# Moving weight splits, a table load and query conversions within the mixer of a two-block transformer kernel

## The edit

It moves work within each engine's program and leaves out none. ScalarE: the Exp table load comes later, the split of the chunk `Q2 + 1 + 3` and the conversion of the pooled rows come before the conversions of the queries, the second query unit is scaled after the first is converted, one tap moves into the head loop, the split of `WO2_POOL + 3` moves from head 4 to head 1, and the splits of `PW2 + 3` and `WO2_CONV + 3` stand ahead of the Sqrt load and the squares of the mixer's output. VectorE: the remainder of `G2_IN + 3` comes before the first index rotation, the second query rotation one round later, the first query remainder after the selection, and the remainder of `WO2_CONV + 3` before the norm.

```diff
--- before.py
+++ after.py
@@ -477,7 +477,7 @@
             part_1 += [("rope", hp)] + ([("o", hp - 1)] if hp else [])
         part_1 += [("pt0", PAIRS - 1), ("pt1", PAIRS - 1), ("o", PAIRS - 1)]
         part_1 += [("merged", b) for b in range(NB)] + ["p"]
-        part_2 = ["poolw", "kit", ("qit", 0), ("qit", 1), ("qit", 2), ("qit", 3), "v", "kd", "kt", ("qt", 0), "pooly", ("qt", 1)]
+        part_2 = ["poolw", "kit", ("qit", 0), ("qit", 1), ("qit", 2), ("qit", 3), "v", "kd", "kt", "pooly", ("qt", 0), ("qt", 1)]
         part_2 += [("pt", 0), "pool"] + [("pt", hd) for hd in range(1, 6)] + ["ota", ("pt", 6), ("pt", 7), "otb", "ly", "pw", "p"]
         part_hi = Signal(semaphore("part_hi"), part_1, part_2)
 
@@ -1135,18 +1135,20 @@
                     make_std(here, "pre", row=1)
                 some_taps(2)
                 next_hi(here, Q2)
-                preload(ACT.Exp)
                 rows_of(("q", 0), "q0", 0)
                 act.wait_ge(*unit_ready.at(here, U2["kt"]))
                 act.activation(ka[0:64, 0, 0:2, :], bank2(U2["kt"])[0:64, :, :], ACT.Copy)
                 act.activation(kb[64:128, 0, 0:2, :], bank2(U2["kt"])[64:128, :, :], ACT.Copy).then_inc(part_hi.event(here, "kt"), 1)
                 some_taps(2)
-                hi_of_unit(here, U2["qt", 0], ("qt", 0), qh[:, 0:2, :], bank2(U2["qt", 0]))
-                rows_of(("q", 1), "q1", 1)
+                next_hi(here, Q2 + 1)
+                preload(ACT.Exp)
                 act.wait_ge(*pooled.at(here, 0))
                 act.activation(pyh, py, ACT.Copy).then_inc(part_hi.event(here, "pooly"), 1)
-                hi_of_unit(here, U2["qt", 1], ("qt", 1), qh[:, 2:4, :], bank2(U2["qt", 1]))
-                some_taps(2)
+                some_taps(1)
+                for i in range(2):
+                    if i:
+                        rows_of(("q", 1), "q1", 1)
+                    hi_of_unit(here, U2["qt", i], ("qt", i), qh[:, 2 * i:2 * i + 2, :], bank2(U2["qt", i]))
 
                 def exps(hd):
                     act.wait_ge(*vec_out.at(here, ("max", hd)))
@@ -1174,15 +1176,13 @@
                     if hd:
                         output(hd - 1)
                     if hd == 0:
-                        some_taps(1)
+                        some_taps(2)
                         for k in range(2):
                             act.wait_ge(*unit_ready.at(here, U2["poolw", k]))
                             last = act.activation(xh[:, 6 + k, :], bank(U2["poolw", k])[:, 0:T], ACT.Copy,
                                                   scale=column(here, V2_PS + k))
                         last.then_inc(part_hi.event(here, "pool"), 1)
-                    if hd == 2:
-                        next_hi(here, Q2 + 1)
-                    if hd == 4:
+                    if hd == 1:
                         next_hi(here, WO2_POOL)
                     if 0 < hd < 6:
                         some_taps(1)
@@ -1206,22 +1206,21 @@
                 last.then_inc(act_out.event(here, "lsilu"), 1)
                 act.wait_ge(*act_out.at(here, "lsilu"))
                 act.activation(lyh, ln_s, ACT.Copy).then_inc(part_hi.event(here, "ly"), 1)
-                preload(ACT.Sqrt)
                 next_hi(here, WO2_LOW)
                 hi_of_unit(here, U2["pw"], "pw", xh[:, 4:6, :], bank2(U2["pw"]))
                 next_hi(here, WO2_HIGH)
+                next_hi(here, PW2)
+                next_hi(here, WO2_CONV)
+                preload(ACT.Sqrt)
                 for b in range(NB):
                     act.wait_ge(*acc_done.at(here, b))
                     act.activation(sq[:, 2 * b:2 * b + 2, :], acc[:, b, :].rearrange("p (a t) -> p a t", a=2), ACT.Square).then_inc(
                         sq_ready.sem, 1)
-                    if b == 0:
-                        next_hi(here, PW2)
                 act.wait_ge(*unit_ready.at(here, U2["mix"]))
                 act.activation(std[:, 0, :], bank(U2["mix"])[:, 0:T], ACT.Sqrt, scale=1.0 / D, bias=eps_col).then_inc(
                     unit_taken.of(U2["mix"]), 1)
 
                 norm_hi(here, 1, V2_MLPPRE, lambda b: (h_new, b))
-                next_hi(here, WO2_CONV)
                 next_hi(here, up_chunk(0))
                 make_std(here, "mlppre")
                 for j in range(MLP_STEPS):
@@ -1773,11 +1772,10 @@
                 v.wait_ge(act_out.sem, act_out.after(here, "gv"))
                 v.tensor_tensor(yp[:, :, PAD2:], av, gv, ALU.mult).then_inc(vec_out.event(here, "glu"), 1)
                 index_queries(0)
+                next_lo(here, G2_IN)
 
                 for c in range(1, 4):
                     rope_unit(("qi", c), c)
-                    if c == 1:
-                        next_lo(here, G2_IN)
                     weighted(c - 1)
                     index_queries(c)
                     next_lo(here, QI2[c])
@@ -1815,10 +1813,8 @@
                         rope_unit(("q", 0), "q0")
                     if r == 5:
                         keys_lo()
-                    if r == 6:
+                    if r == 7:
                         rope_unit(("q", 1), "q1")
-                    if r == 7:
-                        queries_lo(0)
                     chain(here, v.memset(small[:, 26:27], 0.0))
                     src, dst = dst, src
 
@@ -1834,6 +1830,7 @@
                     v.reciprocal(exp_rinv[:, 2 * hd:2 * hd + 2], exp_sums[:, 2 * hd:2 * hd + 2]).then_inc(
                         vec_out.event(here, ("rinv", hd)), 1)
 
+                queries_lo(0)
                 for hd in range(2):
                     masked_scores(here, U2["sc", hd], hd % 2, s2_sb, idx, SCALE2, hd)
                 queries_lo(1)
@@ -1880,6 +1877,7 @@
                 lo_of_unit(here, U2["pw"], "pw", xl[:, 4:6, :], bank2(U2["pw"]), xh[:, 4:6, :])
                 next_lo(here, WO2_HIGH)
                 next_lo(here, PW2)
+                next_lo(here, WO2_CONV)
 
                 def post_norm(name, gain, following, x=None):
 
@@ -1906,7 +1904,6 @@
                     norm_lo(here, *following, banks=(NB - 1,), x=x)
 
                 post_norm("mixpost", V2_MIXPOST, (1, V2_MLPPRE))
-                next_lo(here, WO2_CONV)
                 next_lo(here, up_chunk(0))
                 make_rstd(here, "mlppre")
                 for j in range(MLP_STEPS):
```

## The program it belongs to

```python
a = rmsnorm_2(h, norm_mix_pre[i])
u = jnp.einsum('bsd,de->bse', a, w_in[i])
q, k, v, qi, ki, wi, u_conv, u_pool = jnp.split(u, IN_SPLITS_2, axis=-1)
# partial rotary embedding of q, k, qi, ki
y_attn = dsa_sparse_attention(q, k, v, qi, ki, wi)   # index scores, the 64 best keys of each query, 8 heads
y_conv = conformer_conv(...)                         # gate, 31-tap depthwise convolution, layernorm, silu, product
y_pool = multiscale_pool(...)                        # running means of 2, 4, 8, 16 tokens, product, scale
mix = jnp.einsum('bse,ed->bsd', jnp.concatenate([y_attn, y_conv, y_pool], axis=-1), w_out[i])
h = h + rmsnorm_2(mix, norm_mix_post[i])
m = rmsnorm_2(h, norm_mlp_pre[i])
m = jnp.square(jax.nn.relu(jnp.einsum('bsd,df->bsf', m, w_up[i])))
h = h + rmsnorm_2(jnp.einsum('bsf,fd->bsd', m, w_down[i]), norm_mlp_post[i])
```

## The kernel as it stood

| what | value |
|---|---|
| median of 3 runs | 2012.94 us |
| time of the profiled execution | 2017.22 us |
| its span in the trace | 2015.3 us |
| TensorE busy (PE) | 1933.4 us, 96% |
| VectorE busy (DVE) | 1347.0 us, 67% |
| ScalarE busy (ACT) | 996.5 us, 49% |
| GpSimd busy (POOL) | 241.5 us, 12% |

### One profiled run, no edit

How to read it: one execution, slowest core, us unless ns; L and a number is a source line. 1 busy time by engine, 2 the same in 40 slices (tenths; PEclk the granted TensorE clock), 3 DMA queues, 4 the chain that set the end, 5 groups by cost and what they waited for, 6 DMA issues and landing times.

```text
span 2015.3 us, 36557 instructions
## 1 busy us (share of the span) xinstructions
PE 1933.4 (96%) x15864; PEld 1913.6 (95%) x15864; DVE 1347.0 (67%) x1605; ACT 996.5 (49%) x1231; POOL 241.5 (12%) x168
## 2 busy tenths in 40 slices
PE   7999999999999999999999999988999998889998
PEld 7999999999999999999999999987999998779998
DVE  6655777775558555787775557886755688675556
ACT  5433545464347444545554446766433476653333
POOL 3000100010002000100010001562100026610000
PEclk8999999999999999999999999979999999789999
DMA  7555454455554655545455554413455543235551
GB/s 260 185 185 184 149 170 159 147 189 188 188 194 146 210 189 190 170 129 167 149 169 201 184 184 155 147 48 126 147 195 182 174 154 106 68 117 203 183 188 64
DMA packets 246531, 329.55 MB, mean 164 GB/s; under 512 B 6246, under 2 KB 218788, under 8 KB 246372
## 3 DMA queue, kind: packets, MB, share of 16 engines
q1 hardware_dynamic: 246018, 326.79, 49.0%
q0 software_dynamic: 96, 0.26, 0.1%
q10 hardware_dynamic: 258, 0.16, 0.1%
HBM read 326.14 MB, written 1.05 MB: 162 GB/s over the span
## 4 chain that ended last, share of the span: by engine, by line
PE 79%; DVE 12%; ACT 4%; POOL 2%; issue 2%; DMA 1%; ACTq 0%; POOLq 0%; DVEq 0%; SPq 0%
PE work L1984 18%; PE work L1985 17%; PE work L1986 17%; PE acc L1986 8%; PE acc L1984 8%; PE acc L1985 8%; DVE w_lo L1300 4%; ACT w_hi L796 1%; POOL fa L743 1%; DVE fa L1732 1%; DVE ra L1313 1%; DVE fa L1345 1%; POOL fa L717 1%; PE work L2111 1%; PE acc L2054 1%
## 5 line engine op out<-in xcount | busy, mean ns | idle before, releaser
L1984 PE MATMUL work<-xh,w_hi 128*128 128x256 f32 x2560 | 724.7, 283 | 24.1 <-DVE xl L1334 12.8
L1300 DVE TENSOR_TENSOR w_lo<-raw,w_hi 128x2048 fp32r<-128x2048 f32 (+2 forms) x314 | 707.1, 2262 | 60.1 <-ACT w_hi L796 58.0
L1985 PE MATMUL work<-xl,w_hi 128*128 128x256 f32 x2560 | 721.6, 282 | 0.0
L1986 PE MATMUL work<-xh,w_lo 128*128 128x256 f32 x2560 | 719.9, 281 | 0.0
L796 ACT ACTIVATE w_hi<-raw 128x2048 fp32r<-128x2048 f32 (+2 forms) x314 | 578.5, 1850 | 168.8 <-PE work L1986 85.8
L1984 PEld LDWEIGHTS work<-xh,w_hi 128*128 128x128 f32 x2560 | 485.9, 190 | 28.1 <-issue 23.9
L1985 PEld LDWEIGHTS work<-xl,w_hi 128*128 128x128 f32 x2560 | 486.4, 190 | 0.4
L1986 PEld LDWEIGHTS work<-xh,w_lo 128*128 128x128 f32 x2560 | 486.3, 190 | 0.0
L1345 DVE TENSOR_TENSOR fa<-work,rstd 128x512 f32<-128x512 f32 x168 | 115.3, 690 | 401.0 <-PE work L1986 400.4
L1984 PE MATMUL acc<-ra,w_hi 128*128 128x256 f32 x1344 | 377.8, 281 | 0.0
L1986 PE MATMUL acc<-ra,w_lo 128*128 128x256 f32 x1344 | 377.4, 281 | 0.0
(11 more groups left out here) (287 smaller groups left out, 2292.0 us busy)
## 6 DMA issues: line engine op xcount, KB each, us to landing
raw<-in_ffn_w_gu_dram SPq DMA_DIRECT2D x88, 1024.0 KB, 5.1
raw<-in_w_in_dram SPq DMA_DIRECT2D x52, 1024.0 KB, 5.4
raw<-in_ffn_w_down_dram SPq DMA_DIRECT2D x44, 1024.0 KB, 5.2
raw<-in_w_up_dram SPq DMA_DIRECT2D x32, 1024.0 KB, 5.5
raw<-in_w_down_dram SPq DMA_DIRECT2D x32, 1024.0 KB, 6.9
raw<-in_w_mla_out_dram SPq DMA_DIRECT2D x8, 1024.0 KB, 5.4
raw<-in_w_o_dram SPq DMA_DIRECT2D x8, 1024.0 KB, 5.1
raw<-in_w_ple_gate_dram SPq DMA_DIRECT2D x8, 1024.0 KB, 5.5
```

Source lines behind the costliest of these rows:

```text
L1300: v.tensor_tensor(w_lo[:, s, 0:n], raw[:, r, 0:n], w_hi[:, s, 0:n].bitcast(F32), ALU.subtract).then_inc(lo_done.sem, 1)
L1984: pe.matmul(dst, ah, bh, start=start and i == 0, stop=False, skip_group_check=not group)
L1985: pe.matmul(dst, ah, bl, start=False, stop=False, skip_group_check=not group)
L1986: last = pe.matmul(dst, al, bh, start=False, stop=stop and i == len(pairs) - 1, skip_group_check=not group)
```

## Timing with the edit

Slower: a run takes 1.3% more time than it did.

The changed kernel takes 2039.41 us (median of 4 runs, 2039.07 to 2042.54) beside 2012.93 us before: ratio 1.0134, 95% interval 1.0112 to 1.0154, so 26.5 us slower. The profiled execution took 2041.81 us with a span of 2039.9 us. Its busy times hardly differ from those of before: the work is the same, and the time is in waits.

What follows compares the result with a forecast made beforehand. No single engine bounds the mixer; TensorE runs dry behind a serial query chain. 2 x (3.9 + 1.1 - 1.6) + 2 = +8.8, taken as +7, gave 2020 us, 8 in 10 between 2009 and 2030.

Steps and rivals of the forecast that it cites:

- query chain: Ahead of the first heads: work moved before the first query conversion delays the first masked scores, +3.9 us per layer.
- early remainder: Index stage: a VectorE remainder of 2.28 us now precedes a rotation for which TensorE waits, +1.1 us per layer.
- fold: Behind the mixer: one VectorE remainder less beside GpSimd's fold cuts TensorE's wait of 2.3 us by about 1.6 per layer.
- Tail: Behind the heads: split and table load move ahead of the squares, about +2 us in the first layer, none in the second.
- Head loop: The heads: the split taken out of the loop gives little back, since ScalarE there ran ahead of the scores it needed.
- Overlap: Whole kernel: waits overlap, so the summed +8.8 us was taken as +7.

## Afterwards

### Why the direction was right and the size was wrong

The main cause of the 26.5 us stands behind the heads, where the forecast saw almost nothing. ScalarE's weight split for a chunk of the MLP was moved ahead of the squares of the mixer's output, and its load had not landed: in the first layer ScalarE idled 3.58 us, split for 1.91, loaded the Sqrt table for 1.28, and only then made the first square; in the second it idled 1.39 ahead of the same work. With that one split moved behind the third square and all else as changed, the kernel took 2024.86 us instead of 2039.41, 14.6 us less, and the stretch behind the heads gave 13.6 of them by the traces. With the whole part behind the heads put back it took 2026.83.

The direction was not luck. The three effects that the forecast priced, query chain, early remainder and fold, were to give 6.8 us together and measured 6.3 by the stages. The rest of the loss is what it did not price: 15.4 behind the heads, for which it had 2, and 6.9 in the head loop, for which it had nothing.

Step by step:

- **Tail, the stretch behind the heads, forecast at +2 in the first layer and none in the second: mis-sized.** It measured +7.99 and +7.40. The forecast saw that the load would land late in the first layer, but 2 us leave no room for what TensorE does meanwhile. TensorE's program has the sum of the first square between the second and the third accumulation, so TensorE stopped for 5.83 us with its operands ready, and then ran its remaining accumulations and sums in 8.53 us instead of 6.53, at a mean granted clock of 0.74 instead of 1.00. The Trainium skill, page "PSUM — Partial Sum Buffer", section "Engine vs sequencer instructions", says that ScalarE's, VectorE's and GpSimd's queues are strictly first in, first out and that matmuls start in program order; the trace agrees, with the split's 3.58 of idle time ahead of ready squares and the 5.83 ahead of ready accumulations. For the second layer the forecast let the load land in time, which was wrong too: ScalarE waited 1.39 for it there, TensorE 4.54 for the square, and the accumulations and sums behind it took 9.55 instead of 6.53.
- **Head loop, forecast at nearly nothing: wrong.** It grew by 4.18 and 2.73. The forecast priced only the large split that left the loop and left out the small one that moved from head 4 to head 1. Its buffer is freed by a VectorE remainder in that same head, so ScalarE idled 6.39 and 8.15 us for a load just issued, with the next heads' exponentials behind it. With that split back in head 4 the kernel took 2032.92 us, 6.5 less, and the loop was 1.7 and 2.8 us shorter than before the change. What made it shorter than before stays open: in the first layer the step in which the large split had stood took 4.97 us with it and 4.94 without, which agrees with the forecast that its departure gives little back; in the second the step took 4.26 and 3.42.
- **Query chain, forecast at +3.9 per layer: right.** It measured +3.79 and +4.35. A split of 1.89, a table load of 1.28 with a touch of 0.20, a copy of 0.61 and a tap of 0.89 came ahead of the first query conversion, as forecast. They add up to 4.9; in the first layer the conversion came 4.6 later, counted from the first scaling of a query unit, and 0.8 of that was won back up to the first exponentials. With the old order there the kernel took 2030.39 us, 9.0 less.
- **Early VectorE remainder, forecast at +1.1 per layer: right in kind,** +1.54 and +1.49 by the traces alone; it was not put back by itself.
- **GpSimd's fold, forecast at -1.6 per layer: right in kind, and low.** The stage from the root of the mixer's norm to the root ahead of the MLP got 2.45 and 2.44 us shorter. With one remainder less on VectorE, the last addition of the fold ran without company: 2.65 us before, 0.73 after. Each row of GpSimd is shown with VectorE's remainder nearest to it, first before, then changed:

```profile
1421.24 3.37 DVE L1300 TENSOR_TENSOR w_lo<-raw,w_hi 128x2048 fp32r<-128x2048 f32 x1
1422.54 2.65 POOL L721 TENSOR_TENSOR fa<-fa 128x256 f32<-128x256 f32 x1
```

```profile
1434.01 2.62 DVE L1299 TENSOR_TENSOR w_lo<-raw,w_hi 128x2048 fp32r<-128x2048 f32 x1 [0.68 <-ACT w_hi L796]
1437.86 0.73 POOL L721 TENSOR_TENSOR fa<-fa 128x256 f32<-128x256 f32 x1
```

  With the part behind the heads put back, this remainder included, the addition took 2.66 again. The Trainium skill, page "SBUF — State Buffer", section "SBUF: two separate sides", says that a VectorE operation with two inputs in SBUF and a GpSimd operation that reads SBUF lock each other out for a whole instruction. These rows agree: a weight remainder, which has two such inputs, ran beside the addition before and not after.
- **Overlap, forecast to take the sum from 8.8 down to 7: not seen.** The three priced effects stand in their stages in full or above. The stages follow one another, so that they add up to the whole proves nothing about overlap. The tail, the small split and the query chain, put back one at a time, gave 12.6, 6.5 and 9.0 us, 28.1 together, which is more than the 26.5 and not less, though each of these differences is uncertain by 1 or 2 us.

### What to carry to other kernels

Before a split or conversion is moved earlier on an in-order engine, ask when its input lands and which other engine waits for the instruction that then stands behind it. Here a split of 1.91 us, with waits of 3.58 and 1.39 for its load, made up most of a loss of 8.0 and 7.4 us in the two layers, since TensorE's program had a sum of squares between two accumulations and ran on at a lower clock after its wait. A split whose load is issued only when a buffer is freed in the same head stalled in all eight profiled instances, with ScalarE idle for 2.5 to 8.2 us; in head 4 it did not wait. Price each moved line by itself, also the small ones, and follow a delayed result into the program of the engine that takes it, not only to the end of the stage.

### What was not expected of the hardware

The same load of 256 KB, issued with no other load under way, landed between 2.4 and 4.7 us after its issue: 2.5 and 2.7 in the two layers before, 4.7 and 4.7 in the changed kernel, 2.4 to 4.6 in the four edits. It is 272 packets. In the five slow landings (3.9 to 4.7 us) the last 17 or 18 came singly after all others: in the first layer of the changed kernel 255 had come by 1361.0, and the last 17 came from 1361.7 on. In each of these five a packet of the instruction queue, 0.02 MB, was moved within 2.3 us of the issue; of the seven quick ones two had such a packet. That an instruction fetch holds up a part of the load would fit, but no run shows it.

With a head taking some 4 us, the landing decides how much of a stall such a load becomes, and the head loop moves with it: with the small split in head 1 it took 40.8 to 41.5 us where the load landed in 2.6 to 2.8, and 43.4 to 44.3 where it took 4.6 or 4.7. So in a single execution 2 to 3 us of a difference in a layer can come from this alone.
